# A ring of fourteen instead of twelve half matrices of expert weights, the two new ones in memory that is dead after routing

**Profiler page.** One profiled execution on the slowest core, in us unless ns is written; L12 is line 12 of the kernel. 1 busy time (PEld: TensorE's weight loads), 2 busy tenths in 40 slices (PEclk: granted clock), 3 DMA queues, 4 the chain that ended last, 5 costly groups with the idle time before them and its releaser, 6 DMA issues.

```text
span 841.3 us, 11928 instructions
## 1 busy us (share of the span) xinstructions
PE 667.7 (79%) x4846; PEld 385.6 (46%) x4846; DVE 290.3 (35%) x686; ACT 177.0 (21%) x362; POOL 141.1 (17%) x229
## 2 busy tenths in 40 slices
PE   2196999999999775999994389877899999989600
PEld 1165887888873342444554244322344444333200
DVE  4848196762111442424555611100010111100048
ACT  3222311122224464421211001100110101100132
POOL 4300004657600132100000000000000000000072
PEclk9567999999999998999995589988899999999955
DMA  9945348584693998894119268999998459999362
GB/s 338 256 172 202 104 155 306 160 280 140 205 196 142 392 282 219 327 381 184 55 43 334 92 209 301 336 391 407 396 350 296 181 174 394 393 401 401 160 212 106
DMA packets 92908, 211.86 MB, mean 252 GB/s; under 512 B 8540, under 2 KB 15084, under 8 KB 92565
## 3 DMA queue, kind: packets, MB, share of 16 engines
q1 hardware_dynamic: 81878, 182.48, 61.6%
q0 software_dynamic: 4976, 18.37, 7.3%
q10 hardware_dynamic: 6000, 10.25, 3.3%
HBM read 197.42 MB, written 18.91 MB: 257 GB/s over the span
## 4 chain that ended last, share of the span: by engine, by line
PE 64%; DMA 11%; DVE 10%; SPq 7%; issue 4%; ACT 3%; POOL 1%; ACTq 0%; DVEq 0%; POOLq 0%
PE ps L2420 14%; PE ps L2044 11%; PE ps L2460 9%; PE ps L2326 7%; SPq L635 6%; DMA whalf<-in_w_down 5%; PE ps L1933 5%; DMA ring<-in_cache_v 4%; PE ps L2014 4%; PE ps L1939 2%; PE ps L2157 1%; PE ps L2132 1%; PE ps L1984 1%; DMA const<-in_const 1%; PE ps L2179 1%
## 5 line engine op out<-in xcount | busy, mean ns | idle before, releaser
L2420 PE MATMUL ps<-whalf,xgT 128*128 128x512 f32 (+2 forms) x576 | 176.3, 628 | 14.5 <-DMA whalf<-in_w_up 10.0
L2420 PEld LDWEIGHTS ps<-whalf,xgT 128*128 128x128 f32 (+2 forms) x576 | 67.8, 160 | 115.2 <-issue 110.3
L2460 PE MATMUL ps<-whalf,aT 128*128 128x512 f32 (+2 forms) x288 | 88.7, 643 | 12.8 <-DMA whalf<-in_w_down 11.0
L2044 PE MATMUL ps<-hT,ring 128*128 128x272 f32 x384 | 91.4, 394 | 0.0
L2044 PEld LDWEIGHTS ps<-hT,ring 128*128 128x128 f32 x384 | 71.8, 190 | 15.2 <-issue 1.4
L2460 PEld LDWEIGHTS ps<-whalf,aT 128*128 128x128 f32 (+2 forms) x288 | 33.6, 162 | 60.9 <-issue 58.5
L2326 PE MATMUL ps<-ring,mixT 128*128 128x512 f32 x128 | 58.1, 610 | 1.9 <-ACT mixT L812 1.9
L778 POOL DMA_INDIRECT xg<-h_d,gidx x12 | 11.5, 955 | 244.1 <-PE ps L1933 206.4
L762 POOL TENSOR_TENSOR Sb<-Sb,stat 128x128 f32<-128x128 f32 (+3 forms) x32 | 22.3, 719 | 111.3 <-DVE stat L1579 111.3
L1828 DVE COPY ysb<-ps 128x512 f32<-128x512 f32 x12 | 8.3, 692 | 92.5 <-PE ps L2460 92.5
L1815 DVE SCALAR_TENSOR_TENSOR a_s<-a_t,ps 128x512 f32<-128x512 f32 x12 | 8.3, 688 | 89.5 <-ACT a_t L812 89.5
(11 more groups left out here) (396 smaller groups left out, 940.6 us busy)
## 6 DMA issues: line engine op xcount, KB each, us to landing
whalf<-in_w_down SPq DMA_DIRECT2D x32, 1024.0 KB, 16.0
whalf<-in_w_gate SPq DMA_DIRECT2D x32, 1024.0 KB, 10.1
whalf<-in_w_up SPq DMA_DIRECT2D x32, 1024.0 KB, 15.0
ada_half<-in_ada_w SPq DMA_DIRECT2D x16, 1024.0 KB, 5.3
ring<-in_cache_k SPq DMA_DIRECT2D x8, 1792.0 KB, 8.0
ring<-in_cache_v SPq DMA_DIRECT2D x6, 2048.0 KB, 12.0
ring<-in_ada_w SPq DMA_DIRECT2D x4, 2048.0 KB, 16.8
ring<-in_w_in SPq DMA_DIRECT2D x4, 2048.0 KB, 10.9
```

The costliest lines, as they stand in the source:

```text
L2044: ins = mm(ps[:, z % 2, 0:2 * NCOL], r[:, 512 * k + P * (c % 4):512 * k + P * (c % 4 + 1)], hT[:, k, 2 * h:2 * h + 2, :].rearrange("p a b ...
L2420: ins = mm(out[cols, :], xgT[b][:, k, cols], r[:, 512 * (k % 4):512 * (k % 4 + 1)], start=k == 0, stop=k == KD - 1, **tile_at(m_, n))
L2460: ins = mm(ps[cols, 6 + n2, :], aT[:, t % 2, c, cols], r[:, c0:c0 + 512], start=c == 0, stop=c == 3, **tile_at(m_, n))
```

**Old kernel.**

| What | Before |
|---|---|
| Time, median of 3 runs | 845.99 us (845.0 to 846.4) |
| Profiled execution: time / span | 843.27 us / 841.3 us |
| Mean granted TensorE clock | 0.898 of full speed |
| TensorE matmul busy | 667.7 us (79%) |
| Matmuls of gate and up, `L2420` | x576, 176.3 us busy |
| Matmuls of down, `L2460` | x288, 88.7 us busy |
| Median from issue to landing of a half: gate / up / down | 10.1 / 15.0 / 16.0 us |
| Share of the chain that ended last: issue of halves, `L635` / transfers of down halves | 6% / 5% |

**Computes.**

```python
def hier_moe(h, rg_w, rg_b, re_w, re_b, w_gate, w_up, w_down):
    ...
    g_prob = jax.nn.softmax((t @ rg_w + rg_b).astype(F32), axis=-1)
    g_star = jnp.argmax(g_prob, axis=-1)
    ...
    top_v, top_i = lax.top_k(e_sel, EXPERT_TOP_K)
    ...
    for g in range(N_EXPERT_GROUPS):
        a = (jax.nn.silu(jnp.einsum('td,edf->tef', t, w_gate[g]))
             * jnp.einsum('td,edf->tef', t, w_up[g]))
        out = out + jnp.einsum('tef,efd->td', a * gw[:, g, :, None], w_down[g])
```

**Modification.** Two slots of 8 KB per partition are added to the ring. One lies over the upper part of the tile of transposed router features (`HT + 8192`), where the one-hot slot table of the routing has lain until the gather indices are computed. The other lies over two of the three rows of the samples' second modulation (`TAB + 4096`), which are used up by then; the third row stays. The first twelve halves are loaded as before. Halves 12 and 13, the first routed ones, wait only for the routing (`eid`, `gidx`) and no more for a matmul; each half from 14 on waits for the last use of the half fourteen places earlier. The number of turns of the ring, used by the loop over overflow tiles, is rounded up.

```diff
--- before.py
+++ after.py
@@ -86,7 +86,8 @@
 
 CAPACITY = _capacity()
 W_ORDER, W_LAST = _weight_order()
-W_SLOTS = 12
+W_SLOTS = 14
+STATIC_HALVES = 6 * STATIC
 
 
 CROWS = [r for r in range(PAST) if r >= PAST - WINDOWS[1] or r % DILATIONS[2] < TDEC]
@@ -246,7 +247,8 @@
     ring = [at(f"ring{i}", [P, SLOT], RING + 16384 * i) for i in range(R1)]
     ahalf = [at(f"ada_half{i}", [P, SLOT // 2], RING + 32768 + 8192 * i) for i in range(2)]
     ering = [at(f"ering{i}", [P, SLOT], RING + 16384 * i) for i in range(R2)]
-    whalf = [at(f"whalf{i}", [P, SLOT // 2], RING + 8192 * i) for i in range(W_SLOTS)]
+    whalf = [at(f"whalf{i}", [P, SLOT // 2], off)
+             for i, off in enumerate([RING + 8192 * n for n in range(12)] + [HT + 8192, TAB + 4096])]
 
     NCC = CONST.shape[1]
     assert NCC * 4 <= 5792, NCC
@@ -619,19 +621,22 @@
         expert = {}
         for (w, m, half), n in W_ORDER.items():
             i = n % W_SLOTS
-            if n < W_SLOTS:
+            if n < STATIC_HALVES:
                 continue
             if m not in expert:
                 if not expert:
                     sp.wait_ge(s("eid"), 1)
                 expert[m] = sp.value_load(ranki[0:1, m - STATIC:m - STATIC + 1], min_val=0, max_val=NE - 1)
 
-            old_w, old_m, old_half = next(key for key, at_ in W_ORDER.items() if at_ == n - W_SLOTS)
-            use, tile = W_LAST[old_w, old_m, old_half]
-            if old_half == 0:
-                sp.wait_ge(s("whalf"), use + 1)
+            if n < W_SLOTS:
+                sp.wait_ge(s("gidx"), 1)
             else:
-                sp.wait_ge(done[old_w], tile + 1)
+                old_w, old_m, old_half = next(key for key, at_ in W_ORDER.items() if at_ == n - W_SLOTS)
+                use, tile = W_LAST[old_w, old_m, old_half]
+                if old_half == 0:
+                    sp.wait_ge(s("whalf"), use + 1)
+                else:
+                    sp.wait_ge(done[old_w], tile + 1)
             sp.dma_start(half_dst(w, i), half_src(w, expert[m], half)).then_inc(efull[i], 16)
 
         sp.wait_ge(s("eid"), 2)
@@ -2551,7 +2556,7 @@
         pairs = pe.value_load(npair[0:1, 0:1], min_val=0, max_val=EXTRA // 2)
         with pe.Fori(0, EXTRA // 2) as i:
             with pe.If(pairs > i):
-                t, turn = 2 * i + NREG, i + (len(W_ORDER) // W_SLOTS + 1)
+                t, turn = 2 * i + NREG, i + (-(-len(W_ORDER) // W_SLOTS) + 1)
                 rows_t(t, NREG % 2, 16 * i + 16 * (NREG // 2 + 1))
                 extra_in(t, 0, 0, turn)
                 extra_in(t, 0, 1, turn)
```

**Forecast.** In the expert stage, transfers (DMA at 404 GB/s) and TensorE were taken to bind in turn. Gains of 5.2 + 4.3 + 0.5 = 10.0 us gave a forecast of 836.0 us, between 832.5 and 841.5 us.

**Outcome.** The kernel now needs 1.2% less time.

The kernel takes 833.23 us (median of 4 runs, 832.48 to 835.23) against 845.50 us (median of 4 runs of the kernel before). The ratio over all these runs is 0.9875, 95% interval 0.9849 to 0.9901; on 845.50 us that is 8.4 to 12.8 us. The profiled executions, single ones, have spans of 833.3 us after and 841.3 us before, 8.0 us apart.

A forecast was written before the change was run, and what follows sets the result against it.

The forecast's parts named there:

- second gain: Second transfer-bound stretch, chain ending in the transfer at 762.2 us: two more stored halves gain up to 5.2, put at 4.3 us.
- first gain: First transfer-bound stretch, around the tile four experts share, chain ending in the wait at 571.1 us: ends 5.2 us earlier.
- matmuls at a better clock: Expert stage: matmuls at a better granted clock add 0.5 us of gain.
- The collision with the gather: Two early loads collide with tile 0's gather; at twice its 4.38 us, stalls staying, about 850 us; chance of slower 0.04.

The follow-up runs named there:

- the late start: The kernel after, with halves 12 and 13 made to wait as in a ring of twelve: 832.44 us, ratio 0.9834 to the kernel before.

**Why the prediction was right in its time, and wrong in one reason and one term.**

**The time.** Predicted were 836.0 us (832.5 to 841.5), measured 833.23 us, a ratio of 0.9875 (0.9849 to 0.9901). The main cause is the depth of the ring in the two stretches that are bound by transfers: each time one begins, two more halves of 1 MB have landed or are on their way, so it needs some 5 us of transfers less. In the traces the expert stage becomes 6.0 us shorter up to the end of the long wait in the tile that four experts share (102.4 to 96.3 us), its first part, and 4.8 us shorter from the run of 64 gate and up matmuls behind that tile to the last down product (172.9 to 168.1 us); between the two it becomes 1.4 us longer (29.3 to 30.7 us).

**Two gains, not one: right.** The prediction counted a second gain from halves stored while TensorE binds. With the deeper ring for the loads up to half 51 alone, the first part took 96.5 us and the time from the 64 matmuls on 172.9, at a ratio of 0.9929 (0.9907 to 0.9951). With it for the later loads alone, they took 102.0 and 168.1 us, at 0.9935 (0.9910 to 0.9961). Neither part hands its gain on to the other or takes from it: in between DMA stands nearly still, at 0 to 61 GB/s between 660 and 680 us after the change, so a lead in transfers ends there as full slots, and only more slots make it longer.

**The reason for the first gain: wrong in part.** The prediction let transfers run 5.2 us ahead for two reasons in one: the first two routed halves start near the gather and not after a matmul (in the kernel before at 494.19 and 497.61 us), and each later half may be issued two places earlier. The first of these is not needed. With those two held back to their old time and the fourteen slots kept, the first part took 96.5 us all the same, and the kernel 832.44 us, a ratio of 0.9834 (0.9799 to 0.9868). The reason is that transfers do not bind until about 541 us: they moved 298 GB/s from 494 us on before the change, paced by the slots that TensorE gave back, and 341 GB/s with the late start, which makes up the 2 MB. What counts is how many halves may be landed or on their way when the shared tile begins.

**The sizes.** The sum was 5.2 us for the first gain, 4.3 us for the second and 0.5 us for matmuls at a better clock, 10.0 us in all. The traces show 6.0 and 4.8 us for the two gains and a loss of 1.4 us for the clock, 9.4 us in all. That the sum is so near is luck in part, as the errors nearly cancel. The first term took the 404 GB/s of all DMA for the rate of the loads. From 541 to 591 us before the change the queue of the loads moved 18.82 MB of the 19.87 MB, as its row shows (packets, MB, share of the DMA engines), which is 376 GB/s or 5.6 us for two halves:

```profile
q1 hardware_dynamic: 7424, 18.82, 98.5%
```

The second gain stays under that; of the 5.3 us that TensorE waited for halves after 620 us before the change, 2.4 us, all for down halves, remain. That the median came out 2.8 us under the prediction is not accounted for by the stage: its 9.4 us lie in the interval of 8.4 to 12.8 us, and what makes the two medians 12.3 us apart beyond them is in no trace.

**The collision with the gather: small but there.** The prediction named it as the way to a slower kernel, with a gather of twice its 4.38 us. The gather took 4.97 us after the change and 4.79 us in the other kernel with early loads, against 4.38, 4.43 and 4.36 us in the three kernels without them, and TensorE's first gate matmul came 0.4 to 0.6 us later, counted from the gather's issue. That is what the early start costs, for no gain that a run here shows; the times with and without it, at ratios of 0.9875 and 0.9834 with overlapping intervals, do not settle whether leaving it out is faster.

**The clock.** TensorE's granted clock averaged 0.62 of full speed from 580 to 590 us after the change, between its levels of 1.2 and 2.4 GHz, where the engine was busy for 3.14 of 10 us, and it was 1.00 from 660 to 680 us, where it never paused. The Trainium skill, "TensorE: Matmul & The Clock Gate", section "What's actually happening", says that the throttled state is the default and activity releases it; this trace agrees.

The 0.5 us for a better clock are the term that no run shows. With the deeper ring for the later loads alone, matmuls were busy in the first part for 1.2 us less than before the change (83.67 against 84.84 us), and it took 102.0 us against 102.4. With it for the loads up to half 51 alone, they were busy for 1.7 us less from the 64 matmuls on (163.44 against 165.17 us), and that took 172.9 us as before. Where transfers set the time, faster matmuls came with longer waits. The clock did count right behind the long wait of the shared tile, in a stretch in which TensorE waited for no other half: the 32 down products there took 5.0 us at a granted clock of 0.71 before the change, behind a wait of 6.2 us, and 6.4 us at 0.56 after it, behind a wait of 7.9 us. The traces of all four kernels with fourteen slots have this longer stretch, 30.4 to 30.8 us against 29.3, also the one whose early loads wait as before; so whether the change brings it, or the one trace of the kernel before is a lucky one, stays open.

**What to carry to other kernels.**

When a ring of weight buffers feeds stretches that are bound by transfers in turn with stretches bound by matmuls, a slot more is worth about its transfer time once for each change from one to the other, as long as that stretch still has waits of that length: here two slots, 5.6 us of transfers, gave 6.0 and 4.8 us. Ask of each load whether it waits for bandwidth or for a slot: an earlier start helps only where transfers bind from there on, and where slots pace them the depth alone counts. Do not start bulk loads beside a small transfer that the critical engine is waiting for unless the trace shows a use for them.

**What the runs showed of the hardware.**

With loads of 1 MB issued back to back on one queue, all DMA of the core moved 396 to 398 GB/s over 44 to 50 us in the kernel before, the kernel after and the one with the late start, on one core alone. The loads themselves were 372 to 376 GB/s of it; a gather and a store of 0.5 MB each ran beside them. The Trainium skill, "DMA: Bandwidth & Descriptors", section "Measured (HBM→SBUF, 128 partitions, SWDGE, issued from GpSimd)", has 341 GB/s for one transfer of 1 MB and 425 GB/s for one of 16 MB on a core that runs alone. The stream measured here, issued from SyncE (SP) and not from GpSimd, lies between the two: here a 1 MB load in a queue of several cost less than the single one of that table.

The same part of the program ahead of the expert stage ended at different times in the five profiled kernels, which do not differ there: the gather of tile 0 was issued between 478.83 and 482.65 us. Differences of 1 to 3 us are therefore taken from durations within the stage.
